# Attention stage: the exponentials issued ahead of the previous tiles' PSUM copies, and the bias tables prepared in one place

### Which function is being tuned?

```python
def blocked_dense_attention(q, k, v, scale):
    ...
        s = jnp.einsum('bqhgd,bkhd->bhgqk', q_blk, k,
                       preferred_element_type=jnp.float32) * scale
        p = jax.nn.softmax(s, axis=-1).astype(v.dtype)
        return jnp.einsum('bhgqk,bkhd->bqhgd', p, v)
...
def neighbourhood_attention(q, k, v, rpb, scale):
    ...
        s = jnp.einsum('bqhd,bkhd->bhqk', q_row, k_win,
                       preferred_element_type=jnp.float32) * scale
        row_idx = r0 + jnp.arange(wr) - r + (D_WIN_R - 1)
        bias = rpb_f[:, row_idx[None, :, None], col_idx[:, None, :]]
        s = jnp.where(valid, s + bias.reshape(H, GRID_W, wr * GRID_W)[None], NEG)
        p = jax.nn.softmax(s, axis=-1).astype(v.dtype)
        return jnp.einsum('bhqk,bkhd->bqhd', p, v_win)
```

### Which lines change?

On ScalarE, iteration i now issues the exponential of unit i first and the copy of unit i-2 behind it. On VectorE, both bias tables of a head pair in D are now prepared inside `peak` of the first query tile of that pair, behind the wait for its scores; before, each was prepared behind `peak` two units ahead, one table in each of two successive iterations.

```diff
--- before.py
+++ after.py
@@ -1485,18 +1485,6 @@
             @block.scalar
             def _(act):
                 for i in range(n + 2):
-                    if i >= 2:
-                        u = i - 2
-                        p, qt = units[u]
-                        k0, k1 = span(u)
-                        act.wait_ge(*s['turned'].at(u + 1))
-                        if p >= 2 and qt == 0:
-                            act.wait_ge(*s['weighted'].at(p - 1))
-                        for j in range(g):
-                            ins = act.activation(pt[:, p % 2, j, k0:k1, qt * P:(qt + 1) * P],
-                                                 ps[:, turn_bank(u, j), 0:(k1 - k0) * P].rearrange("p (b q) -> p b q", q=P),
-                                                 ACT.Copy)
-                        ins.then_inc(*s['turncopied'].up())
                     if i < n:
                         gr = groups[units[i][0]]
                         w = width(i)
@@ -1510,6 +1498,18 @@
                         ins.then_inc(*s['exped'].up())
                         if gr.sink is not None:
                             act.activation(stat(i, 5), stat(i, 4), ACT.Exp).then_inc(*s['act'].up())
+                    if i >= 2:
+                        u = i - 2
+                        p, qt = units[u]
+                        k0, k1 = span(u)
+                        act.wait_ge(*s['turned'].at(u + 1))
+                        if p >= 2 and qt == 0:
+                            act.wait_ge(*s['weighted'].at(p - 1))
+                        for j in range(g):
+                            ins = act.activation(pt[:, p % 2, j, k0:k1, qt * P:(qt + 1) * P],
+                                                 ps[:, turn_bank(u, j), 0:(k1 - k0) * P].rearrange("p (b q) -> p b q", q=P),
+                                                 ACT.Copy)
+                        ins.then_inc(*s['turncopied'].up())
 
             @block.vector
             def _(dve):
@@ -1530,6 +1530,10 @@
                     if shaped[u]:
                         if u >= 2 and shaped[u - 2]:
                             dve.wait_ge(*s['exped'].at(u - 1))
+                        if gr.bias and qt == 0:
+                            for j in range(g):
+                                shape_bias(p, j)
+                            dve.wait_ge(*s['vec'].now())
                     for j in range(g):
                         src = ps[:, bank(u, j), 0:w]
                         if shaped[u]:
@@ -1566,8 +1570,6 @@
                 for i in range(n + 6):
                     if i < n:
                         peak(i)
-                    if i + 2 < n and units[i + 2][1] in (0, 1) and groups[units[i + 2][0]].bias:
-                        shape_bias(units[i + 2][0], units[i + 2][1])
                     if 0 <= i - 1 < n:
                         scale_rows(i - 1)
                     p, part = divmod(i - 6, 4)
```

### What did one profiled run look like?

How to read it: one execution, slowest core, us unless ns; L and a number is a source line. 1 busy time by engine, 2 the same in 40 slices (tenths; PEclk the granted TensorE clock), 3 DMA queues, 4 the chain that set the end, 5 groups by cost and what they waited for, 6 DMA issues and landing times. The chain is left out here.

```text
span 3087.8 us, 34892 instructions
## 1 busy us (share of the span) xinstructions
PE 2959.2 (96%) x14166; PEld 1922.1 (62%) x14166; DVE 1497.1 (48%) x3045; ACT 625.8 (20%) x1294; POOL 0.3 (0%) x5
## 2 busy tenths in 40 slices
PE   7899999999999999999999999999999999999997
PEld 2445468888644454788886445456654554588886
DVE  2483354453334733557736983444442303566653
ACT  3271220000114612200001012422220102222200
POOL 0000000000000000000000000000000000000000
PEclk9999999999999999999999999999999999999998
DMA  3102222222221132222222111211112331222222
GB/s 121 46 1 89 68 82 83 83 99 89 92 68 51 36 98 75 82 89 82 70 94 82 55 48 62 68 42 43 36 43 75 96 102 55 82 82 83 95 82 75
DMA packets 61360, 224.30 MB, mean 73 GB/s; under 512 B 6928, under 2 KB 7056, under 8 KB 60432
## 3 DMA queue, kind: packets, MB, share of 16 engines
q1 hardware_dynamic: 61200, 222.07, 21.8%
HBM read 219.95 MB, written 2.10 MB: 72 GB/s over the span
## 5 line engine op out<-in xcount | busy, mean ns | idle before, releaser
L934 PE MATMUL ps<-h,ring 128*128 128x512 f32 x784 | 358.5, 604 | 2.5 <-PEq L2935 2.5
L934 PEld LDWEIGHTS ps<-h,ring 128*128 128x128 f32 x784 | 145.1, 192 | 170.2 <-issue 165.4
L1662 PE MATMUL ps<-h,ring 128*128 128x256 f32 x1008 | 240.2, 382 | 6.1 <-DVE u L1684 4.6
L922 PE MATMUL ps<-h,ring 128*128 128x512 f32 x512 | 223.9, 596 | 8.1 <-DVE h L988 8.1
L1662 PE MATMUL ps<-h_sums,w_sums 128*128 128x256 f32 x1008 | 224.4, 379 | 0.0
L1662 PEld LDWEIGHTS ps<-h,ring 128*128 128x128 f32 x1008 | 192.0, 191 | 35.4 <-DVE u L1684 5.7
L1662 PEld LDWEIGHTS ps<-h_sums,w_sums 128*128 128x128 f32 x1008 | 191.8, 190 | 25.8
L922 PEld LDWEIGHTS ps<-h,ring 128*128 128x128 f32 x512 | 97.9, 191 | 129.4 <-issue 118.6
L1069 DVE TENSOR_TENSOR x<-x,ps 128x512 f32<-128x512 f32 x48 | 33.0, 688 | 226.4 <-PE ps L922 226.4
L598 PE MATMUL ps<-hid_sums,d_sums 128*128 128x256 f32 x528 | 121.8, 379 | 0.0
L922 PE MATMUL ps<-o_x,ring 128*128 128x512 f32 x256 | 110.6, 593 | 3.7 <-PEq L1409 3.7
(11 more groups left out here) (546 smaller groups left out, 4580.2 us busy)
## 6 DMA issues: line engine op xcount, KB each, us to landing
ring<-stream_dram SPq DMA_DIRECT2D x395, 512.0 KB, 3.6
bias<-bias_dram SPq DMA_DIRECT2D x8, 448.0 KB, 4.1
mem<-mem_dram SPq DMA_DIRECT2D x3, 1024.0 KB, 4.8
x<-x_dram SPq DMA_DIRECT2D x1, 2048.0 KB, 7.5
out_dram<-x SPq DMA_DIRECT2D x8, 256.0 KB, 2.5
constants<-constants_dram SPq DMA_DIRECT2D x1, 1088.0 KB, 10.2
rope_ab<-ropes_dram SPq DMA_DIRECT2D x4, 256.0 KB, 6.7
s_big<-s_big_dram SPq DMA_DIRECT2D x1, 1024.0 KB, 4.9
```

Of the source, the lines that this page charges most:

```text
L922: mm = pe.matmul(out, w, r, start=(k == 0), stop=(k == len(rhs) - 1))
L934: mm = pe.matmul(out, w, r, start=(k == 0), stop=(k == len(rhs) - 1))
L1662: mm = pe.matmul(ps[:, bank + at, 0:256], w(k), x(k), start=start and k == 0, stop=k == 3, skip_group_check=not start)
```

### How fast was the old version?

| | |
|---|---|
| median of 3 runs | 3091.15 us (3089.68 to 3092.16) |
| profiled execution, its own time | 3089.68 us |
| its span | 3087.8 us |
| TensorE busy | 2959.2 us (96%) |
| VectorE busy | 1497.1 us (48%) |
| ScalarE busy | 625.8 us (20%) |
| mean granted TensorE clock | 0.99 |
| A and B, copies and transposes | from 142 to 240 us |
| C and D | from 958 to 1076 us |

### What happened to the run time?

The edit cost 1.3% of the run time.

The changed kernel takes 3132.74 us (median of 4 runs, 3123.12 to 3133.82) against 3091.36 us before (median of 4 runs): 1.0128 times as long, 95% interval 1.0107 to 1.0148. Its profiled execution took 3131.65 us, with a span of 3129.8 us, 42.0 more than before.

What follows compares the result with a forecast made beforehand. TensorE was taken to be at its limit in A, 3.10 us a unit. Terms of +7 (A), +8 (B), +4 (C), +6 (D), +9 (tables) and -2 (cross stages) gave +32 us: 3123 us, between 3108 and 3136.

Steps and rivals of the forecast that it cites:

- The loop in A: In A, the copy behind the exponential makes two units take 7.4 us, 3.7 each, 0.6 more than now: +7 us.
- B would go from 2.4 to about 2.9 us a unit: In B, the same loop with narrower tiles takes 2.9 us a unit, against 2.4 now: +8 us.
- C 4: In C, deeper score products and a longer TensorE unit leave half of A's loss: +4 us.
- The same loop would cost 6 us in D: In D, the loop gives 3.7 us a unit, against 3.35 now: +6 us.
- The two bias tables of a head pair: In D, two tables of 1.08 us each stand on the loop between scores and maxima, four times: +9 us.
- The cross stages: There transposes alternate banks, so the loop is loose and earlier exponentials may give back about 2 us.
- The strongest way to the other side: Exponentials about a microsecond sooner remove most short TensorE gaps, copies still in time: near 3082 us; chance of faster 0.04.

### Why was the prediction right, and where its sizes were off?

The main cause of the loss is the copy that empties the two PSUM banks of the transposes. TensorE can't turn the next unit until both banks are copied, and with the exponential issued ahead of the copy, the copy waits for the maxima of scores that TensorE has only just made. The loop runs over two units: scores, maxima, exponentials, copy, then turn, values and scores of TensorE. With the order on ScalarE changed alone, the kernel took 3116.21 us against 3091.4 before, 24.8 of the 41.4 us that the whole change cost. In the changed kernel the first two stages, A (dense) and B (windowed), had 20.5 us of waits of TensorE for copies, where the kernel before had 0.3.

Giving the same changed kernel a third transpose bank and a signal for each copy, so that the loop is loosened, took it from 3132.74 to 3104.6 us; the same two things in the kernel before changed nothing (3090.94 against 3091.4 us). That is 28 of the 41 us, the low clock that some of the waits brought on included. In A, B and C (dense with wider heads), where the granted clock was that of the kernel before (0.97 from 142 to 192 us, 1.00 in the rest), the loss fell from 19.2 to 4.4 us. This goes against the other reading, in which the earlier exponentials themselves slow the engines, as their order was the same with three banks. How much of the cure is the bank and how much the signal was not separated.

1. *The loop in A would take 7.4 us for two units, 3.7 each, in place of 3.1.* It took 7.28 (3.64 each): 4.09 from the end of the scores to the next turn (168.38 to 172.47), and 3.19 for turn, values and scores. The step holds, though the sum let the exponentials start at 169.79, where the copy ended, and they started at 169.67. It could be foreseen because the timeline showed TensorE without a gap at 3.10 us a unit, so there was nothing to win, while maxima, exponentials and copy with TensorE's turn, values and scores came to more around the loop than TensorE's two units, 6.2.

2. *B would go from 2.4 to about 2.9 us a unit; A and B would lose 15 us and C 4.* A lost 7.4 us where 7 were forecast, B 6.4 where 8 were, and C 5.4. The 2.4 was too low, because 33.6 us were divided by 14 units whose starts lie only 13 steps apart; counted by steps, B went from 2.6 to 3.0 us a unit. The sizes of A, B and C missed in both directions and partly made up for each other (19.2 us against 19). With ScalarE's order changed alone, these stages took the same 99.1 and 59.4 us as in the changed kernel, so the order owns all of it.

3. *The same loop would cost 6 us in D, the neighbourhood attention.* With the order changed alone, D lost 5.7 us, at 7.42 us for two units. This holds as well.

4. *The two bias tables of a head pair, now prepared between its first scores and their maxima, would cost 9 us more in D.* This term was mis-sized: D lost 19.0 us in all, 13.3 more than with the order alone. With only the tables moved D lost 4.9 us, 1.6 of them through the low clock at one pair's start. What the term left out is the clock. Each pair now starts with TensorE idle for up to 3.33 us, and after three of these waits the granted clock was at its lower level, 1.2 GHz. Turn, values and scores after them took 5.61, 4.70 and 4.43 us (1060.50 to 1066.11, 1041.88 to 1046.58 and 1080.04 to 1084.47) where the same three take 3.06 at full clock (1098.40 to 1101.46): 2.55, 1.64 and 1.37 us, 5.6 in all. 13.3 less 5.6 is 7.7, against the 9 of the sum. By the Trainium skill, page "TensorE: Matmul & The Clock Gate", section "What's actually happening", "the default state is throttled, and activity releases the throttle"; the trace agrees, with a granted clock of 0.50 behind the wait of 3.33 us and of 1.00 again from 1066 us on, when TensorE had worked since 1060.50. But after the equal wait ahead of 1098.40 it stayed at 1.00. With the order alone, whose longest wait for a copy in D was 0.7 us, D stayed at full clock.

5. *The cross stages would give back 2 us.* They gave nothing. From first score to the end of the last output copy the three took 26.3, 26.3 and 37.1 us before, and 26.1, 26.1 and 37.3 after. Their transposes alternate between banks by unit, and the new order does no harm there. But there was little to bring forward. In two neighbouring units of the first cross stage the exponential started 0.64 and 0.90 us after the start of its maxima before, and 0.65 and 0.64 after. TensorE's waits for scaled rows in that stage went from 3.4 to 3.1 us.

The sum said 3123 us and the measurement 3132.74. The two missed terms are 2 us in the cross stages and, net, 4 in D (19.0 against 15); the rest of the 42.0 us between the spans is 0.7 us ahead of A, 1.5 between B and C and 1.6 behind D, stretches in which both kernels do the same work. The low clock in D is in part luck of the execution: four of the five executions of the changed kernel took 3131.65 to 3133.82 us at a mean granted clock of 0.987 or 0.988, and the fifth took 3123.12 us at 0.990. A difference of 0.002 to 0.003 over 3130 us is 6 to 9 us by estimate; which stretches were spared in that execution no trace shows.

The two parts of the change don't add up: alone they cost 24.8 and 3.1 us, together 41.4, 13.5 more. D shows 19.0 - 5.7 - 4.9 = 8.4 of that. The low clock makes up 4.0 of the 8.4, as it cost 5.6 us in D of the changed kernel, 1.6 with the tables alone and nothing with the order alone. The other 4.4 are the loop. Without low clock, a pair of heads in D takes 13.4 us before, 14.1 with the tables alone, 14.8 with the order alone and 17.0 with both (1080.04 to 1098.40, less 1.37). The two tables of 2.1 us cost 0.7 us where TensorE waits for nothing but the scaled rows, and 2.2 where they stand on the loop of the copy.

Another 5.6 us lie in the long stretch behind D, which took 2025.8 us in the changed kernel, 2021.9 with the order alone, 2022.5 with the tables alone and 2024.2 before, with the same work. Much of this is the clock again. Behind one pause there, 16 matmuls took 8.80 us in the changed kernel and before, where the granted clock fell to 0.50, and 7.11 and 7.10 us with the order alone and the tables alone, where it stayed at 1.00. That is 1.7 us twice, 3.4 of the 5.6; the rest was not followed up. The stretch ahead of A, 142.7, 143.9, 142.1 and 142.0 us in the same order, takes 1.3 us of the sum back.

The strongest way to the other side, in which the earlier exponential would shorten TensorE's small gaps, could have ended near 3082 us. It did not come about: in A TensorE had no gap to close, in all four stages together it waited only 9.9 us for scaled rows before the change, and the copies were not in time.

### What carries over to other kernels?

Before moving one engine's work ahead of another piece of its work, follow the buffer that the postponed piece sets free. Sum the durations around that loop (here 4.1 us of maxima, exponentials and copy, and 3.2 of TensorE) and divide by the number of units that the buffers let it span. If the result exceeds what the busiest engine needs for a unit, expect the move to cost the difference in every unit, here 3.64 less 3.10 us in A. A third buffer with a signal for each copy, worthless before (3090.94 us), took back 28 us here. Work put on such a loop costs nearly its full length (7.7 us in D for four pairs of tables of 2.1 us each). And the idle time that it leaves on TensorE can cost more through the clock: after three of the four waits of 2.6 and 3.3 us, 1.4 to 2.6 us each.

### What did the runs show of the hardware that was not expected?

The same idle time does not always lower the clock. In D of the changed kernel, turns that came after 3.33 us of idle time took 1.94 us twice and 1.06 us once. With only the place of the bias tables changed, four turns came after 1.71 us of idle time, and the clock stayed at full around three of them and fell to 0.50 at the fourth.

Far from the change, in stretches in which all kernels do the same work, the same is seen. Behind D, 16 matmuls stand after the same pause of 2.47 us, first in the kernel before and then with only ScalarE's order changed:

```profile
1981.81 8.80 PE L934 MATMUL ps<-h,ring 128*128 128x512 f32 x16 [2.47 <-PEq L2935]
```

```profile
2011.16 7.11 PE L934 MATMUL ps<-h,ring 128*128 128x512 f32 x16 [2.47 <-PEq L2935]
```

The granted clock was 0.50 in the first (from 1984 to 1986 us) and 1.00 in the second (from 2014 to 2016 us). Between B and C, a pause of 2.23 us of TensorE met full clock before and the low clock after. First the kernel before, then the changed one (columns as in the windows of D, the granted clock third from the end):

```profile
680.00:682.00 2.00, 2.00 (x11) 1.77 (x10) 1.97 (x4) 0.74 (x1) 0.00 (x0) 1.00 1.00 356
```

```profile
694.00:696.00 2.00, 2.00 (x5) 1.64 (x6) 1.97 (x4) 1.10 (x1) 0.00 (x0) 0.50 0.90 360
```

The traces with such a low stretch there (the changed kernel, the order alone, three transpose banks with and without the change) took 732.5 to 733.2 us from the last score of B to the first of C, the two without it (before, the tables alone) 731.6 and 731.5. So a change that only moves later work in time can gain or lose one or two microseconds elsewhere. The same section of the Trainium skill's page "TensorE: Matmul & The Clock Gate" says that the chip's watch on activity is free-running and doesn't restart with the kernel; these rows agree with that but do not prove it.
